# Entry of two feed-forward layers: three units computed together, squares summed on GpSimd

## The edit

TensorE runs units 0, 1 and 2 of the first part together: for each operand tile, nine matmuls into three banks. The weights of units 2 and 3 are therefore split ahead of and beside the residual, those of units 4 and 5 at places of their own in the first round of four. The squares of `n_f0` and `n_f1` are summed as those of six other norms: tiles 0 to 5 by five additions on GpSimd, then three sums on TensorE, two ahead of the last operand tile and one behind it. VectorE and ScalarE run their first round of four outside the loop.

```diff
-SUMMED = ("n_wo", "n_f0out", "n_ow", "n_f1out", "n_f2", "n_final")
+SUMMED = ("n_wo", "n_f0", "n_f0out", "n_ow", "n_f1", "n_f1out", "n_f2", "n_final")
...
+WIDE = 3
+FIRST_AHEAD = ((), (4,), (), (5,))
...
     def one(i, r):
-        if ahead is not None:
+        if ahead is not None and wide and isinstance(i, int) and i == 0:
+            for u in FIRST_AHEAD[r]:
+                ahead_of(ahead, FLAT.index((name, u)))
+        elif ahead is not None:
             v = r + LEAD
             ahead(name, i + v // SLOTS, v % SLOTS, first[v % SLOTS] + i + v // SLOTS)
         body(i, r, first[r] + i)
...
# ScalarE, layer 1 (o_w), then="f1gu0"
                 over_units(act, phase, body, high)
+                if then is not None:
+                    ahead_of(high, FLAT.index((then, 0)) + 2)
                 root_mean(name)
+                if then is not None:
+                    ahead_of(high, FLAT.index((then, 0)) + 3)
...
# ScalarE, layer 0 (w_o)
                     ahead_of(high, WO + u + SLOTS)
+                elif u == UNITS["w_o"] - 1:
+                    ahead_of(high, FLAT.index(("f0gu0", 0)) + 2)
...
             root_mean("n_wo")
+            ahead_of(high, FLAT.index(("f0gu0", 0)) + 3)
             late_norm("n_f0", "f0", x_updated("w_o"))
...
# VectorE, layer 0 (layer 1 likewise)
-            for u in range(SLOTS, UNITS["w_o"] + LEAD):
+            for u in range(SLOTS, UNITS["w_o"] + LEAD + 1):
                 ahead_of(low, WO + u)
             root("n_wo")
             dve.wait_ge(x_back, 16)
             residual("w_o", ("norm_g", 8), "f0")
+            ahead_of(low, FLAT.index(("f0gu0", 0)) + 3)
             root("n_f0")
...
# ScalarE and VectorE
-                    over_units(dve, f"{tag}gu{p}", gate_up, low)
+                    wide = tag != "f2" and p == 0
+                    over_units(dve, f"{tag}gu{p}", gate_up, low, peel=int(wide), wide=wide)
...
# TensorE
                 def body(i, r, c):
                     hi, lo = operand(r)
                     kt = KS[name][r]
+                    if wide is not None and isinstance(i, int) and SLOTS * i + r < WIDE:
+                        if r == 0:
+                            wide_start(name, (hi, lo), ready, wide)
+                        return
                     pe.wait_ge(w_split[r], c + 1)
                     pe.wait_ge(bank_free[r], c)
                     for k in range(kt):
-                        if norm_in is not None and isinstance(i, int) and i == 0 and r == 0:
-                            sum_squares(norm_in, k)
...
+            def wide_start(name, operand, ready, norm):
+
+                hi, lo = operand
+                for u in range(WIDE):
+                    pe.wait_ge(w_split[u], START[name][u] + 1)
+                    pe.wait_ge(bank_free[u], START[name][u])
+                for k in range(DT):
+                    if k == DT - 1:
+                        sum_squares(norm, DT - 3)
+                        sum_squares(norm, DT - 2)
+                    ready(0, k)
+                    for u in range(WIDE):
+                        for n, (w, a) in enumerate(((w_hi, hi), (w_lo, hi), (w_hi, lo))):
+                            mm = pe.matmul(bank[u][:, :], w[u][:, k, :], a[:, k, :], start=(k == 0 and n == 0),
+                                           stop=(k == DT - 1 and n == 2))
+                        if k == DT - 1:
+                            mm.then_inc(unit_done[u], 1)
+                sum_squares(norm, DT - 1)
```

More of the change, by code:

```diff
@@ L212, in head_unit, with over_units @@
     return u % SLOTS, START["heads"][u % SLOTS] + u // SLOTS
-def over_units(eng, name, body, ahead=None, peel=0):
+WIDE = 3
+FIRST_AHEAD = ((), (4,), (), (5,))
+def over_units(eng, name, body, ahead=None, peel=0, wide=False):
     n, first = UNITS[name], START[name]
     def one(i, r):
-        if ahead is not None:
+        if ahead is not None and wide and isinstance(i, int) and i == 0:
+            for u in FIRST_AHEAD[r]:
+                ahead_of(ahead, FLAT.index((name, u)))
+        elif ahead is not None:
             v = r + LEAD
@@ L237, in over_units @@
     for u in range(SLOTS * main, n):
-        if ahead is not None:
+        if ahead is not None and wide and u < SLOTS:
+            for later in FIRST_AHEAD[u]:
+                ahead_of(ahead, FLAT.index((name, later)))
+        elif ahead is not None:
             g = FLAT.index((name, u)) + LEAD
@@ L646, in late_norm, with square_units @@
                 root_mean(name)
-            def square_units(phase, name, source, read=None, tag=None):
+            def square_units(phase, name, source, read=None, tag=None, then=None):
                 def body(i, r, c):
@@ L907, in gate_up @@
                                 .then_inc(hid_high, 1)
-                    over_units(act, f"{tag}gu{p}", gate_up, high)
+                    wide = tag != "f2" and p == 0
+                    over_units(act, f"{tag}gu{p}", gate_up, high, peel=int(wide), wide=wide)
                     if p < len(PARTS) - 1:
@@ L1000, in _ @@
             square_units("o_w", "n_ow", lambda j: m[:, j, :],
-                         lambda i, r: act.activation(tile(m, SLOTS * i + r), bank[r][:, :], ACT.Copy))
+                         lambda i, r: act.activation(tile(m, SLOTS * i + r), bank[r][:, :], ACT.Copy), then="f1gu0")
             late_norm("n_f1", "f1", x_updated("o_w"))
@@ L1652, in _ @@
             over_units(dve, "o_w", lambda i, r, c: None, low)
+            ahead_of(low, FLAT.index(("f1gu0", 0)) + 2)
             root("n_ow")
             residual("o_w", ("norm_g", 40), "f1")
+            ahead_of(low, FLAT.index(("f1gu0", 0)) + 3)
             root("n_f1")
@@ L1797, in _, with dense @@
         def _(pe):
-            def dense(name, operand, ready=None, then=None, norm_of=None, norm_in=None, inside=None):
+            def dense(name, operand, ready=None, then=None, norm_of=None, wide=None, inside=None):
                 def body(i, r, c):
@@ L1822, in dense @@
                 if norm_of is None:
-                    over_units(pe, name, body, peel=int(norm_in is not None or inside is not None))
+                    over_units(pe, name, body, peel=int(name not in STRAIGHT and (wide is not None or inside is not None)))
                 else:
@@ L2143, in ffn @@
                     dense(f"{tag}gu{p}", lambda r: opnd["a"], normed(tag),
-                          norm_in={"f0": "n_f0", "f1": "n_f1"}.get(tag) if p == 0 else None)
+                          wide={"f0": "n_f0", "f1": "n_f1"}.get(tag) if p == 0 else None)
                     def hidden_low(r, k):
```

## What the kernel has to compute

```python
def rmsnorm(x, g):
    y = x * lax.rsqrt(jnp.mean(x * x, axis=-1, keepdims=True) + NORM_EPS)
    return y * g

def conv_ffn(x, w_in, conv_w, conv_b, w_out):           # D_FF 2816
    gate, up = jnp.split(x @ w_in, 2, axis=-1)
    gp = jnp.pad(gate, ((0, 0), (CONV_W - 1, 0), (0, 0)))
    gc = conv_b
    for j in range(CONV_W):                               # 3
        gc = gc + gp[:, j:j + T, :] * conv_w[j]
    return (jax.nn.gelu(gc) * up) @ w_out

for layer in range(DEPTH):                                # 2
    ...                                                   # m: the mixer's product with w_o (layer 0), o_w (layer 1)
    x = x + rmsnorm(m, norm_g[layer, 1])
    f = conv_ffn(rmsnorm(x, norm_g[layer, 2]), ffn_w_in[layer], ...)
    x = x + rmsnorm(f, norm_g[layer, 3])
```

## The kernel as it stood

| | before |
|---|---|
| time, median of 3 runs | 2308.81 us |
| the profiled execution's own time | 2314.76 us |
| its span in the trace | 2313.0 us |
| TensorE busy | 2175.7 us (94%) |
| VectorE busy | 1296.9 us (56%) |
| ScalarE busy | 932.4 us (40%) |
| GpSimd busy | 114.5 us (5%) |
| mean granted TensorE clock | 0.971 of full speed |
| chain that ended last | TensorE 85%, VectorE 11%, ScalarE 2% |

### One profiled run, no edit

The page is one execution under the profiler, slowest core; times in us unless marked ns, Lnnn a source line. Parts: engine busy times, 40 slices in busy tenths (PEclk is TensorE's granted clock), DMA queues, the critical chain, the costliest instruction groups (busy, mean ns, idle before and its releaser), DMA issues.

```text
span 2313.0 us, 36898 instructions
## 1 busy us (share of the span) xinstructions
PE 2175.7 (94%) x14590; PEld 1703.1 (74%) x14590; DVE 1296.9 (56%) x1940; ACT 932.4 (40%) x1486; POOL 114.5 (5%) x128
## 2 busy tenths in 40 slices
PE   4999999988999999689998999998899999999997
PEld 2866666676888888367776888886667787888886
DVE  4766867865645545755636646455644545434344
ACT  4754433434533323346634423233345434322222
POOL 0002212211000000000000000001000000000001
PEclk8999999979999999899989999999999999999999
DMA  3310010013233323010211323322120232332321
GB/s 128 92 44 24 15 28 15 24 49 109 92 102 95 102 91 91 18 61 28 68 47 57 106 91 100 100 84 89 50 69 28 76 114 88 100 100 92 100 90 64
DMA packets 53030, 168.94 MB, mean 73 GB/s; under 512 B 6920, under 2 KB 11144, under 8 KB 52768
## 3 DMA queue, kind: packets, MB, share of 16 engines
q1 hardware_dynamic: 52896, 167.07, 23.1%
HBM read 164.95 MB, written 2.10 MB: 72 GB/s over the span
## 4 chain that ended last, share of the span: by engine, by line
PE 85%; DVE 11%; ACT 2%; issue 1%; DMA 0%; SPq 0%; DVEq 0%; ACTq 0%
PE bank L1815 58%; PE bank L2303 3%; PE bank L1910 2%; PE bank L1875 2%; PE bank L2196 2%; PE bank L1927 2%; PE bank L1841 1%; PE bank L1997 1%; PE bank L2009 1%; PE bank L2233 1%; PE bank L2215 1%; DVE rstd L1110 1%; PE bank L2313 1%; DVE x L1128 1%; DVE tmp L1139 1%
## 5 line engine op out<-in xcount | busy, mean ns | idle before, releaser
L1815 PE MATMUL bank<-a_hi,w_hi 128*128 128x512 f32 x1288 | 515.5, 400 | 22.0 <-DVE a_lo L1150 15.2
L1815 PE MATMUL bank<-a_hi,w_lo 128*128 128x512 f32 x1288 | 504.4, 392 | 0.0
L1815 PE MATMUL bank<-a_lo,w_hi 128*128 128x512 f32 x1288 | 504.0, 391 | 0.0
L1104 DVE TENSOR_TENSOR w_lo<-w_raw,w_hi 128x1024 fp32r<-128x1024 f32 (+3 forms) x322 | 370.0, 1150 | 224.3 <-ACT w_hi L609 218.4
L609 ACT ACTIVATE w_hi<-w_raw 128x1024 fp32r<-128x1024 f32 (+3 forms) x322 | 311.8, 971 | 192.2 <-PE bank L1815 180.5
L1815 PEld LDWEIGHTS bank<-a_hi,w_hi 128*128 128x128 f32 x1288 | 243.6, 189 | 87.1 <-issue 18.3
L1815 PEld LDWEIGHTS bank<-a_hi,w_lo 128*128 128x128 f32 x1288 | 243.9, 189 | 54.2 <-issue 5.1
L1815 PEld LDWEIGHTS bank<-a_lo,w_hi 128*128 128x128 f32 x1288 | 243.6, 189 | 51.2
L1815 PE MATMUL bank<-b_hi,w_hi 128*128 128x512 f32 x616 | 243.0, 395 | 15.0 <-DVE b_lo L1162 15.0
L1815 PE MATMUL bank<-b_hi,w_lo 128*128 128x512 f32 x616 | 240.6, 391 | 0.0
L1815 PE MATMUL bank<-b_lo,w_hi 128*128 128x512 f32 x616 | 240.5, 390 | 0.0
(11 more groups left out here) (327 smaller groups left out, 3290.6 us busy)
## 6 DMA issues: line engine op xcount, KB each, us to landing
w_raw<-in_f0gu SPq DMA_DIRECT2D x44, 512.0 KB, 3.6
w_raw<-in_f1gu SPq DMA_DIRECT2D x44, 512.0 KB, 3.6
w_raw<-in_f2gu SPq DMA_DIRECT2D x44, 512.0 KB, 3.6
w_raw<-in_f0dn SPq DMA_DIRECT2D x16, 512.0 KB, 3.6
w_raw<-in_f1dn SPq DMA_DIRECT2D x16, 512.0 KB, 3.6
w_raw<-in_f2dn SPq DMA_DIRECT2D x16, 512.0 KB, 3.6
w_raw<-in_kl SPq DMA_DIRECT2D x12, 512.0 KB, 3.6
w_raw<-in_in SPq DMA_DIRECT2D x10, 512.0 KB, 3.6
```

Source lines behind the costliest of these rows:

```text
L1104: dve.tensor_tensor(w_lo[r][:, 0:n, :], raw[r][:, 0:n, :], w_hi[r][:, 0:n, :].bitcast(F32), ALU.subtract).then_inc(w_split[r], 1)
L1815: mm = pe.matmul(bank[r][:, :], w[r][:, k, :], a[:, k, :], start=(k == 0 and n == 0), stop=(k == kt - 1 and n == 2))
```

## On the chip

Change in run time: +0.65%.

The changed kernel takes 2324.45 us (median of four runs, 2323.89 to 2325.52) against 2308.82 us of the kernel before in the same set of runs: a ratio of 1.0065, 95% interval 1.0051 to 1.0080, so 15.6 us slower. A later set of runs gave 2324.47 against 2308.38 us, 1.0058 (1.0040 to 1.0076).

The account below looks back on a forecast made before the run. VectorE's residual was taken to bound the kernel at the entry. Two entries gave +3 and +1 us, taken as +2.7 since the clock's cost may be smaller: 2311.5 us, range 2306 to 2316.5.

Parts of the forecast that it names:

- the residual's length: At the entry, VectorE's residual bounds the kernel; TensorE fills some 13 us of tile arrival with one unit and eight sums.
- the norm's later reciprocal: At each entry, the last sum stands behind unit 2, delaying rstd; stalls return the 5.8 us gain and about 1.5 us more.
- a weight copy: At f1, the copy ahead of the square root delays the table load and the preceding norm's rstd by 1.05 us.
- When the three units end: In the residual, 72 matmuls (16.3 us) and two sums (about 0.9 us) let unit 2 end near 586, about 5.8 us gained.
- the low clock: At the start of the residual's matmuls, a low clock was estimated to cost 1.7 us in all.
- Unit 4's split: Behind both convolution steps, it ends 10.2 us after unit 2; TensorE finishes unit 3 at 6.3 and stalls 3.9 us.
- unit 5's: Behind the second gate, this split ends near 18.2 us after unit 2; the second stall is 2.5 us.
- from the gelu to the next convolution: In the gate chain ahead of unit 5's split, 6.0 us before, 4.8 without the 1.2 us split in it.
- its strongest rival: Splits of units 4 and 5 reach TensorE in time, each entry keeps 5.8 us, 2298 us; faster by over 0.2%: 0.14.

## Afterwards

### Why the prediction was wrong

**The main cause.** The change is 15.6 us slower, and the largest part of it, 8.1 us, comes from the squares of the two norms, which are now added on GpSimd beside VectorE's residual, the one thing that the entry waits for. With the additions cut to 32 of 512 columns and all else as in the change, the two feed-forwards, measured from the reciprocal (`rstd`) ahead of the residual to the reciprocal of the output's norm, took 380.8 and 380.2 us instead of 385.2 and 383.8 (379.9 and 379.9 before), and the kernel 2315.68 us. Of these 8.1 us, 1.2 are a stretch of half clock at the first entry that the kernel with the cut additions does not have; that the additions bring it about is not shown. The kernel before with nothing but these additions put on GpSimd took 2322.29 us against 2309.18, ratio 1.0060. Each addition holds one VectorE instruction up by 1.0 to 1.1 us, five times at each entry. This is the step of the prediction that failed: it forecast 2.7 us more, with the residual's length taken from the kernel before, and had no term for what GpSimd does to it. It counted the sums that TensorE sheds and not what their new place costs. Of the rest of the 15.6 us, 1.2 come from the norm's later reciprocal and 1.0 from a weight copy, both forecast, and some 5 go with a dip of the clock elsewhere in the kernel; each is told below.

The trace of before had a row that gave it away. In the product ahead of `f1`, where another norm was already summed on GpSimd, the timeline reads (start, duration, engine, line, operation):

```profile
1205.18 1.29 POOL L599 TENSOR_TENSOR gconv<-gconv,sq 128x512 f32<-128x512 f32 x1 [4.15 <-ACT sq L617]
...
1206.09 1.47 DVE L1104 TENSOR_TENSOR w_lo<-w_raw,w_hi 128x1024 fp32r<-128x1024 f32 x1 [3.97 <-ACT w_hi L609]
...
1222.41 1.23 DVE L1104 TENSOR_TENSOR w_lo<-w_raw,w_hi 128x1024 fp32r<-128x1024 f32 x1 [3.97 <-ACT w_hi L609]
```

The same split takes 1.47 us where an addition is under way and 1.23 us where none is. 0.24 us looks like a small slowing, but it fits a stop for most of the 0.38 us that the addition had left. In the residual VectorE has no gaps, and there an addition of 1.29 us holds it up by 1.0 to 1.1 us, most of its length.

The Trainium skill (SBUF — State Buffer, section Who interferes with whom) states the rule: "A DVE instruction with two SBUF inputs contends with a GpSimd instruction that reads SBUF", and the one that comes second waits. The trace after agrees, with either engine as the one that waits: at 566.0 us VectorE's 0.69 us operation took 1.83 us beside an addition of 1.29, and at 569.2 us GpSimd's addition took 1.83 us beside an operation of VectorE that took its 0.69.

**When the three units end.** The prediction had unit 2, the last of the three that run together, end 26.7 us behind the reciprocal ahead of the residual, from 72 matmuls, two sums and 1.7 us for the low clock. Measured at the first entry: 30.7 us, and 27.5 us with the additions cut to 32 columns. So the sum was right to 0.8 us but for GpSimd. Of the 5.3 us by which the additions lengthen that residual, 3.2 reach the end of unit 2.

**The norm's rstd, and so the weight splits of units 4 and 5, come later and give the gain back.** This held. Unit 4's split ended 9.4 us behind unit 2 (forecast 10.2), unit 5's at the second entry 16.6 us behind it (forecast 18.2), and at that entry TensorE stood for 3.3 and 1.3 us (forecast 3.9 and 2.5). I had expected 1.5 us worse than before per entry from this; without GpSimd's hindrance it measured 0.9 and 0.3 us. The time of the second split was off by 0.8 us because the first came earlier, and by 0.7 us between the two: from the gelu to the next convolution took 4.2 us, where I had 4.8 from the old kernel.

**It is the time of rstd, not the place of the splits.** The prediction named the splits as what TensorE waits for, and its strongest rival was that they reach TensorE in time, for 2298 us. With the splits of both units put ahead of the gate's chain, the feed-forwards stayed at 385.3 and 385.0 us, and TensorE waited 4.1 us at the first entry for banks and for unit 6's split. With the norm's last sums put two tiles earlier and the additions cut to 32 columns, they fell to 377.1 and 376.4 us and the kernel to 2303.55 us against 2308.38. That is what the three units, with the sums off TensorE, are worth here, some 3 us per entry, once nothing holds VectorE up and `rstd` does not wait for them. With the additions cut, the two norms' sums are incomplete, so these times are a bound and no finished kernel; earlier sums with full additions were not tried.

**The low clock.** After the 3.3 us stall at the first entry the granted clock was 0.51 from 598.5 to 605.0 us, and 14 matmuls came 0.43 us apart in place of 0.23, about 2.9 us. At the second entry the same stall left the clock at 1.00. The prediction left this out. Since the slower matmuls also hide the 1.3 us stall for unit 5, the net price is smaller: from the norm's reciprocal to that of the output took 352.9 us at the first entry and 351.7 at the second. These 1.2 us are nearly the whole difference between the 5.3 us that the first feed-forward lost and the 4.0 of the second.

**The weight copy at the second entry.** Forecast: 1.05 us more ahead of the second residual, since ScalarE copies unit 2's weights ahead of the table load and the square root. Measured by the chain of waits after (start us, us, what):

```profile
1232.45 1.04 ACT w_hi L619
...
1233.51 0.27 ACT L634
...
1234.80 0.70 ACT std L634
```

The table load begins only at 1233.51, behind the copy. From the end of the last matmul ahead of this square root to the reciprocal behind it took 4.26 us (1231.26 to 1235.52) against 3.31 before (1226.49 to 1229.80), 0.95 us more. This term was right.

**What stays open.** The traced parts sum to 5.3 + 4.0 + 1.0 = 10.3 us, which is nearly all of the 10.8 us between the two traced executions (2325.52 and 2314.76); the medians are 15.6 us apart. Both traces hold the same dip of the clock near the end of the attention, far from the change and in code that it leaves alone. Stretches of the trace before (span, then busy time of the engines, clock, DMA):

```profile
1155.90:1160.90 5.00, 3.12 (x25) 3.01 (x24) 3.47 (x9) 2.13 (x7) 0.00 (x0) 0.90 0.02 7
1160.90:1165.90 5.00, 5.00 (x21) 4.39 (x20) 0.58 (x2) 1.66 (x6) 0.00 (x0) 0.50 0.00 0
```

of the trace after:

```profile
1160.50:1165.50 5.00, 3.02 (x24) 2.92 (x24) 3.52 (x9) 2.07 (x7) 0.00 (x0) 0.92 0.03 11
1165.50:1170.50 5.00, 5.00 (x21) 4.50 (x21) 0.58 (x2) 1.77 (x6) 0.00 (x0) 0.50 0.00 0
```

and of the change with the additions cut to 32 columns, at the same place of the program:

```profile
1156.20:1161.20 5.00, 3.12 (x29) 3.01 (x28) 3.51 (x9) 2.49 (x7) 0.00 (x0) 1.00 0.02 7
1161.20:1166.20 5.00, 3.57 (x24) 2.78 (x23) 1.96 (x7) 2.18 (x9) 0.00 (x0) 1.00 0.00 0
```

After nearly the same idle time (1.9, 2.0 and 1.9 of 5 us) the granted clock falls to 0.50 in the first two and stays at 1.00 in the third. The stage from the reciprocal near 1020 us to the one ahead of the second residual takes 212.0, 213.1 and 207.2 us. So the change is not needed for the dip; what differs is how many runs seem to have it. In the later set of runs seven of eight of the change lay between 2322 and 2326 us and one at 2316.3, while 13 of 17 of before lay between 2303.9 and 2310.2 and 4 between 2314 and 2315.4. Between the lower times of each kernel (2316.3, and 2307.4 as the median of 13) lie 8.9 us, between the higher ones (medians 2324.6 and 2314.4) 10.2, close to the 10.3 us of the traces. By this reading some 10 of the 15.6 us are the change's own work at the two entries, and some 5 come from the dip. That the untraced runs hold the same dip is inferred from their times, and whether the change makes it more likely was not tried.

### What to carry to other kernels

Before work is moved to GpSimd, look at what VectorE does in the same microseconds: where VectorE is the engine that everyone waits for, an addition on the idle engine can be paid at most of its length (here 1.0 to 1.1 of 1.29 us), and a few tenths on a partly overlapping row of the old trace are the sign of it. When products are started earlier, ask what the first reader of their banks needs; if that is a norm that is now computed behind them, the start moves and the end does not. Moving the reduction's last sum forward by two tiles was worth 3.7 us per entry here, once the additions were cut short, and moving its consumers about was worth nothing.

### What the runs showed of the hardware that was not expected

A GpSimd addition does not hold VectorE up for its whole recorded span. An addition of 32 columns was recorded at 0.81 us, and a VectorE addition that began in the same moment took its usual 0.69 us; beside one of 512 columns, recorded at 1.29 us, it took 1.83 us and ended 0.55 us behind it, which is less than its own 0.69. That only the part of the instruction that moves data excludes the other engine would fit this; it was not tested apart.

TensorE's clock did not answer equal gaps equally. After a stall of 3.3 us it fell to half at the first entry and stayed up at the second, in both traces of the change; with the additions cut to 32 columns the first entry kept 1.00 after the same stall and the second fell to 0.50 from 1263 to 1266 us. After 2 us of idle time in the attention it fell in some executions and not in others, and the stage around it was 4 to 6 us longer where it did: 212.0 us before against 207.8 with only the sums moved to GpSimd, and 213.1 after against 207.2 with the additions cut.
